# Projections that read one input joined into one stage, over one weight ring and four bank pairs

**Profile.** The page is one execution under the profiler, slowest core; times in us unless marked ns, Lnnn a source line. Parts: engine busy times, 40 slices in busy tenths (PEclk is TensorE's granted clock), DMA queues, the critical chain, the costliest instruction groups (busy, mean ns, idle before and its releaser), DMA issues. The chain is left out here.

```text
span 5690.8 us, 78492 instructions
## 1 busy us (share of the span) xinstructions
PE 4744.4 (83%) x32970; PEld 3211.1 (56%) x32970; DVE 1636.6 (29%) x3498; ACT 1026.9 (18%) x1749; POOL 195.1 (3%) x333
## 2 busy tenths in 40 slices
PE   6789999999977897867867899664599999999996
PEld 2356766676675444434543344222277777777775
DVE  0245565555551104322553100256200000000001
ACT  1223333333321104211122100101100000000001
POOL 0000010010110000000000000000000000000000
PEclk8799999999988998978988999877699999999998
DMA  9400000000001110011100122130277777777774
GB/s 412 176 27 17 26 26 22 20 26 26 9 30 52 37 67 5 30 38 41 33 5 30 66 74 93 54 130 22 84 301 293 281 286 281 273 284 293 276 293 161
DMA packets 86560, 668.09 MB, mean 117 GB/s; under 512 B 8800, under 2 KB 12128, under 8 KB 41568
## 3 DMA queue, kind: packets, MB, share of 16 engines
q1 hardware_dynamic: 80336, 641.80, 29.4%
q0 software_dynamic: 5904, 21.50, 1.0%
HBM read 630.49 MB, written 32.77 MB: 117 GB/s over the span
## 5 line engine op out<-in xcount | busy, mean ns | idle before, releaser
L2693 PEld LDWEIGHTS ps<-mr_xg,mr_up_ring 128*128 128x128 f32 x8448 | 991.8, 196 | 138.4 <-issue 138.4
L2693 PE MATMUL ps<-mr_xg,mr_up_ring 128*128 128x128 f32 x8448 | 995.4, 280 | 70.7 <-issue 69.4
L666 PE MATMUL ps<-u,dn_ring 128*128 128x256 f32 (+1 forms) x1536 | 588.6, 513 | 46.4 <-ACT dn_eg L939 39.3
L2747 DVE TENSOR_TENSOR mr_hidden<-mr_act,ps 128x256 f32<-128x256 f32 x144 | 57.4, 399 | 1482.1 <-ACT mr_act L2728 1482.1
L2705 PE MATMUL ps<-mr_down_ring,mr_hidden 128*128 128x512 f32 x1056 | 477.0, 592 | 0.0
L666 PEld LDWEIGHTS ps<-u,dn_ring 128*128 128x128 f32 x1536 | 274.4, 194 | 186.2 <-issue 102.0
L2181 PE MATMUL ps<-arena,ffn_ring 128*128 128x512 f32 x704 | 307.5, 598 | 29.1 <-DVE hidden L2335 15.2
L2728 ACT ACTIVATE mr_act<-ps 128x256 f32<-128x256 f32 x144 | 52.6, 366 | 1380.6 <-PE ps L2693 1380.6
L2705 PEld LDWEIGHTS ps<-mr_down_ring,mr_hidden 128*128 128x128 f32 x1056 | 189.6, 191 | 183.6 <-issue 183.6
L774 PE MATMUL ps<-dn_y,dn_xx 64*64 64x64 f32 x3840 | 241.2, 224 | 37.4 <-ACT dn_y L1009 37.1
L2181 PEld LDWEIGHTS ps<-arena,ffn_ring 128*128 128x128 f32 x704 | 133.8, 191 | 202.8 <-issue 179.4
(11 more groups left out here) (513 smaller groups left out, 5549.4 us busy)
## 6 DMA issues: line engine op xcount, KB each, us to landing
mr_up_ring<-moe_up SPq DMA_DIRECT2D x120, 2048.0 KB, 8.5
mr_down_ring<-moe_down SPq DMA_DIRECT2D x120, 1024.0 KB, 7.9
mod_ring<-mod_w SPq DMA_DIRECT2D x36, 2048.0 KB, 11.5
dn_ring<-dn_w SPq DMA_DIRECT2D x48, 512.0 KB, 3.5
mr_up_ring<-moe_up_narrow SPq DMA_DIRECT2D x24, 1024.0 KB, 4.8
ffn_ring<-ffn_up SPq DMA_DIRECT2D x22, 1024.0 KB, 4.7
mr_down_ring<-moe_down_narrow SPq DMA_DIRECT2D x24, 512.0 KB, 3.4
ffn_d_ring<-ffn_down SPq DMA_DIRECT2D x8, 1408.0 KB, 6.7
```

The source lines that it names most:

```text
L666: done = nc.tensor.matmul(k.ps[:, bank + b, 0:n], ring[:, i % RING, kt * P:(kt + 1) * P], u[:, kt, t0:t0 + n], start=(kt == 0), stop=(kt = ...
L2693: last = nc.tensor.matmul(k.ps[:, ch % 2, (m * width + f) * P:(m * width + f + 1) * P], up_ring[:, ch % UR, at * P:(at + 1) * P], xg[:, kt ...
L2747: nc.vector.tensor_tensor(hidden[:, ch % 2, 0:n], act_out[:, ch % 2, 0:n], k.ps[:, ch % 2, n:2 * n], ALU.mult).then_inc(h_ready, 1)
```

**Timings so far.**

- median of 3 runs: 5686.62 us (5684.95 to 5691.09)
- profiled execution, its own time: 5692.4 us
- its span in the trace: 5690.8 us
- TensorE (PE) busy: 4744.4 us, 83%
- VectorE (DVE) busy: 1636.6 us, 29%
- ScalarE (ACT) busy: 1026.9 us, 18%
- granted TensorE clock, mean: 0.914
- instructions in the trace: 78492
- attention projections, first to last matmul: 1984.5 to 2157.8 us
- mLSTM projections, first to last matmul: 2483.4 to 2652.7 us

**Reference program.**

```python
def project(u):                     # attention_mixer, u_lat 512 tokens, u_ctx 256 tokens
    p = u @ w_in
    q, k, v, z = jnp.split(p, ...)  # q and z 1024 wide, used for the 512 tokens; k and v 256 wide, for all 768
...
y_lat = finish(blocked_gqa(ql, k_all, v_all), zl)   # finish multiplies by silu(z)

p = u @ w_in                        # even_layer, the mLSTM part; each 512 wide
q_m = silu(depthwise_conv(p[..., OFF_MQ:OFF_MK], ...))
k_m = silu(depthwise_conv(p[..., OFF_MK:OFF_MV], ...))
v_m = p[..., OFF_MV:OFF_MO]
o_m = p[..., OFF_MO:OFF_MG]         # later through a sigmoid
kv_mc = uc @ w_in[:, OFF_MK:OFF_MO] # k and v also for the 256 tokens of the context
```

**Change tried.** A new helper `linears` takes a list of projections that read the same input. All their tiles are numbered through and written out one after another, with no loop and no stage boundary between projections. The ring has four slots, PSUM is used as four pairs of banks, and each pair has a counter of its own that says when it is free. The three attention projections become one stage, and the four of the mLSTM another. Other callers of `linear` are unchanged.

```diff
--- before.py
+++ after.py
@@ -436,6 +436,60 @@
             eng.wait_ge(taken, nt)
 
         block.vector(take) if on == "vector" else block.scalar(take)
+def linears(k, name, src, kt_n, jobs):
+    nc = k.nc
+    S = 4
+    steps, g = [], 0
+    for w, nt, spans, evacuate, on in jobs:
+        for t in range(nt):
+            steps.append((g, w, t, spans, evacuate, on))
+            g += 1
+    with ExitStack() as c:
+        sem = lambda n: c.enter_context(nc.semaphore(f"{name}_{n}"))
+        ring = c.enter_context(nc.sbuf_tensor(f"{name}_ring", [P, S, kt_n * P], FP32))
+        w_ready, free = [sem(f"w_ready{s}") for s in range(S)], [sem(f"free{s}") for s in range(S)]
+        tile_done = sem("tile_done")
+        block = c.enter_context(nc.Block())
+
+        @block.sync
+        def _(sp):
+            for g, w, t, _, _, _ in steps:
+                if g >= S:
+                    sp.wait_ge(tile_done, g + 1 - S)
+                sp.dma_start(ring[:, g % S, :], w[t]).then_inc(w_ready[g % S], 16)
+
+        @block.tensor
+        def _(pe):
+            for g, _, _, spans, _, _ in steps:
+                pe.wait_ge(w_ready[g % S], 16 * (g // S + 1))
+                if g >= S:
+                    pe.wait_ge(free[g % S], g // S)
+                for kt in range(kt_n):
+                    for b, (t0, n) in enumerate(spans):
+                        last = nc.tensor.matmul(k.ps[:, 2 * (g % S) + b, 0:n], ring[:, g % S, kt * P:(kt + 1) * P],
+                                                src(kt, t0, n), start=(kt == 0), stop=(kt == kt_n - 1))
+                last.then_inc(tile_done, 1)
+
+        def take(eng, engine):
+            for g, _, t, spans, evacuate, on in steps:
+                if on == engine:
+                    eng.wait_ge(tile_done, g + 1)
+                    evacuate(t, g % S, [k.ps[:, 2 * (g % S) + b, 0:n] for b, (_, n) in enumerate(spans)]).then_inc(free[g % S], 1)
+
+        @block.vector
+        def _(dve):
+            take(dve, "vector")
+            for s in range(S):
+                dve.wait_ge(free[s], (len(steps) - s + S - 1) // S)
+
+        @block.scalar
+        def _(act):
+            take(act, "scalar")
 
 
 def delta_gates(k, u):
@@ -1570,10 +1624,11 @@
         nc.vector.tensor_copy(tile(raw_k, t, 1, CTX), banks[0])
         return nc.vector.tensor_copy(tile(raw_k, t, MLAT, LAT), banks[1])
 
-    linear(k, "mq", k.io["l0_w_mq"], src, KT, PAIRS, lat, take_q)
-    linear(k, "mk", k.io["l0_w_mk"], src, KT, PAIRS, spans_of(TOK), take_k)
-    linear(k, "mv", k.io["l0_w_mv"], src, KT, PAIRS, spans_of(TOK), take_tile(k, "vector", mv))
-    linear(k, "mo", k.io["l0_w_mo"], src, KT, PAIRS, lat, take_tile(k, "scalar", mo, ACT.Sigmoid), on="scalar")
+    linears(k, "mlstm", src, KT, [
+        (k.io["l0_w_mq"], PAIRS, lat, take_q, "vector"),
+        (k.io["l0_w_mk"], PAIRS, spans_of(TOK), take_k, "vector"),
+        (k.io["l0_w_mv"], PAIRS, spans_of(TOK), take_tile(k, "vector", mv), "vector"),
+        (k.io["l0_w_mo"], PAIRS, lat, take_tile(k, "scalar", mo, ACT.Sigmoid), "scalar")])
 
 
 def mlstm_convolve(k, raw_q, raw_k, q, kk, acc):
@@ -3010,12 +3065,10 @@
                     norm_modulate(k, "n1", h, u, TOK, k.vec("norm_g1"),
                                   [(0, CTX, modulation(32, 1), modulation(24, 1)), (CTX, LAT, modulation(32, 0), modulation(24, 0))])
                     kv, q, z = sb2("att_kv", [P, 4, TOK]), sb2("att_q", [P, KT, LAT]), og[:, 0:KT, 0:LAT]
-                    linear(k, "att_kv", k.io["att_w_kv"], lambda kt, t0, n: u[:, kt, t0:t0 + n], KT, 4, spans_of(TOK),
-                           take_tile(k, "vector", kv))
-                    linear(k, "att_q", k.io["att_w_qz"][0:KT], lambda kt, t0, n: u[:, kt, t0:t0 + n], KT, KT, lat,
-                           take_tile(k, "vector", q), unroll=4)
-                    linear(k, "att_z", k.io["att_w_qz"][KT:2 * KT], lambda kt, t0, n: u[:, kt, t0:t0 + n], KT, KT, lat,
-                           take_tile(k, "scalar", z, ACT.Silu), unroll=4, on="scalar")
+                    linears(k, "att_in", lambda kt, t0, n: u[:, kt, t0:t0 + n], KT, [
+                        (k.io["att_w_kv"], 4, spans_of(TOK), take_tile(k, "vector", kv), "vector"),
+                        (k.io["att_w_qz"][0:KT], KT, lat, take_tile(k, "vector", q), "vector"),
+                        (k.io["att_w_qz"][KT:2 * KT], KT, lat, take_tile(k, "scalar", z, ACT.Silu), "scalar")])
                     tables = sb2("rope_sb", [P, 2 * LAT + P])
                     load(k, "rope_tables", tables[:, :], "rope")
                     rope = (tables[:, 2 * LAT:2 * LAT + P], tables[:, 0:LAT], tables[:, LAT:2 * LAT])
```

**Outcome.** Faster: a run takes 1.4% less time than it did.

The kernel after the change takes 5606.14 us (median of 4 runs, 5605.01 to 5609.69), against 5688.85 us for the kernel before in the same comparison (5684.95 to 5691.27). The ratio is 0.9856, with a 95% interval of 0.9839 to 0.9873. The gain is 83 us; 46 us had been forecast. The forecast of 5,640 us and its range (5,629 to 5,655 us) lie above the measured time.

What follows compares the result with a forecast made beforehand. The prediction took TensorE to bound the kernel where the change acts, and summed boundary waits, eviction waits and slow clock as 25.6 + 7 + 13 = 46 us. It expected 5,640 us, 5,629 to 5,655 us in 8 of 10 cases.

Steps and rivals of the forecast that it cites:

- Five waits at stage boundaries: Attention and mLSTM projections: TensorE's waits for the next ring's first weight tile, 4.9 to 5.3 us each, vanish wholly, 25.6 us.
- seven waits of a round for the evictions: Middle of each old projection stage: the wait for the last round's evictions goes, about 1 us in each, 7 us.
- The slow matmuls after each boundary: First matmuls after a boundary run at 1.2 GHz; five of seven projection stages should keep 2.4 GHz, about 13 us.
- The sum that ended with the touched stages: Joined attention and mLSTM projections: 25.6 + 7 + 13 = 46 us, all on the path, as nothing else runs beside them.
- added are unrolled instructions [...], which cost little: Two new stages: unrolled instructions and two more starting transfers cost little, as TensorE starts one tile per 4.6 to 7 us.
- Straight-line code that starves TensorE's sequencer: Joined stages: code fetched anew costs 2.5 us at each of 36 tiles, 90 us; kernel near 5,730 us; slower: 0.02.

**Why the prediction was right for the stages that it summed and wrong for the kernel.**

The kernel became 83 us faster, where 46 us had been forecast. The joined stages gave 50 us. Another 32 us came from the loop over the expert blocks, some 1,470 us later, whose source is the same: it went from 1504.7 to 1472.7 us, because the change moved its code against the blocks in which TensorE's instructions are fetched.

**Five waits at stage boundaries, forecast at 25.6 us, and seven waits of a round for the evictions, forecast at 7 us: right.** Before, TensorE stood idle for 32.6 us within the seven projections, and after the change for less than 0.1 us. The transfer for each tile is asked for three tiles ahead, and no wait for weights is left but the first of each stage.

**The slow matmuls after each boundary, forecast at 13 us: right.** TensorE's busy time for the same matmul instructions fell by 17.5 us, from 310.0 to 292.5 us, with the granted clock up from 0.95 and 0.93 to 0.99. Behind the five boundaries the first round of tiles had taken 13.9 us longer than the second round of the same projections; that is the forecast term. A second part isn't clock: a matmul of 512 columns is shown with 0.59 us though the next one starts 0.43 us after it in a full row, and at each of the 12 seams that went this 0.16 us, 1.9 us in all, was counted in full. The remaining 1.7 us lie in the first matmuls of the two joined stages, and why these were less slow than before stays open. The changed stages gained 50 us by the traces, where 46 had been forecast. With the expert loop put back to its old place in the code by 28 idle instructions (waits that are already met), the changed kernel took 5638.8 us, against 5684.3 us for the kernel before in the same comparison. That this lies 1 us from the forecast of 5,640 us is in part luck: these medians give 45.5 us for the joined stages, the traces 50.

**The sum that ended with the touched stages, and in it "added are unrolled instructions [...], which cost little": this step failed.** The prediction took the gain of the joined stages for the gain of the kernel, and had no term for stages whose source stays the same. It judged the added instructions by the pace of the tiles in the joined stages, "one tile per 4.6 to 7 us" (the traces show about 7 us, and 10.5 us where the context is included). What they changed lay further on. The diff put 740 more instructions of TensorE ahead of the expert loop, and with them moved the place where that loop lies against the blocks of 256 instructions in which code is fetched. This gave 32 of the 83 us. The loop of 1,647 instructions lay in eight blocks before and after, and its code was fetched anew at each of its 11 jumps back: TensorE stalled at the jump, and again at the next border between blocks. Before, 28 instructions stood between the loop's first matmul and that border, too few to cover the next fetch: TensorE stalled there at all 11 jumps, and waited 69.4 us for issue in total. After, it was 56 instructions, the second stall came at 9 of 11 jumps and was shorter, and the wait was 48.4 us; fewer slow matmuls after stalls gave 11 us more. The proof goes both ways. With 28 idle instructions ahead of the loop, the changed kernel had the loop's 1505 us back. With 228 in the old kernel, which puts the loop exactly two blocks ahead of its place in the changed one, the loop took 1472.6 us without any other change. That the shift brought a gain, and no loss, was luck of the count.

**Straight-line code that starves TensorE's sequencer, named as the strongest way to a slower end: it did not happen.** In the joined stages TensorE is busy for 153.35 of 153.4 us and for all of 139.1 us. No run shows the 2.5 us a tile that this way was priced with. Code fetched in order came in time; what stalled was the jump back of a long loop. The danger had been seen, but in the new straight-line code and not in the old loop behind it.

**A larger effect lay beside it.** Where the loop falls into seven blocks instead of eight it is not fetched again at all: both stalls go, the clock stays at 1.00 (2.4 GHz), and the loop takes 1404 to 1406 us, 99 to 100 us less than in the kernel before. The kernel before, with 36 idle instructions and nothing else, took 5588.1 us, less than the changed kernel's 5606.1 us. The attention joined alone took 5567.0 us, because its count of instructions happened to put the loop into seven blocks (the loop took 1404.3 us). And the whole change with 202 idle instructions took 5548.7 us.

**What to carry to other kernels.**

A change that adds or removes instructions moves every loop behind it. So compare the traces stage by stage over the whole kernel, and distrust a gain or loss in a stage whose source is the same: look there for idle time put down to issue after each jump back, and at the packets of the instruction queue. A long loop on one engine is worth placing on purpose: here 36 idle instructions under a wait that was there anyway took the kernel before from 5684.3 to 5588.1 us, 96 us, more than the change that was to be judged. Between projections that read one input, a shared ring and a counter for each bank pair take away the boundary, the wait of the round and the slow clock behind it, 50 us for 36 tiles here.

**What the runs showed of the hardware.**

- Code is fetched in packets of 16.4 KB, 256 instructions (4.41 MB in 269 packets). A loop of 1,647 instructions of TensorE over seven such blocks is kept between passes (165 to 169 packets in the whole run, about as many as TensorE's program has blocks). Over eight, with 33 or 61 instructions from its head to the first border, it is fetched anew, about nine packets for each jump (266 to 269). The Trainium skill says, on the page "Runtime: NRT & Kernel Launch" in the section on instruction fetch mechanics, that TensorE's instruction memory holds 128 KiB or 2,048 instructions, which is eight blocks, and in the same place that a taken branch to a target outside the current window of two blocks waits for a fetch. The runs fit the first statement, if one of the eight blocks is taken by the one fetched ahead, which was only argued. They don't agree with a window of two blocks on TensorE: a jump back over more than six blocks cost no fetch where the loop lay in seven.
- A jump to code that isn't held cost 2.8 to 4.3 us. The next border cost 1.6 to 4.5 us more where it came 28 instructions behind the first matmul, and 0.3 to 2.8 us or nothing where it came 56 behind.
- The first matmul instructions after such a stall often ran at half speed (1.2 GHz). In the kernel before, 14 of them took 3.2 to 3.4 us instead of 1.8 us at 5 of 11 jumps; over one such run the granted clock is 0.54, where it is 1.00 over one that took 1.8 us. The stalls ahead of the two kinds were alike (3.0 to 3.7 and 2.8 to 3.5 us), and what decides between them is not known. Of the 99 us that the loop lost in eight blocks in the kernel before, 69 us were idle time and 30 us matmuls that ran slower.
- With only four instructions of the loop in the eighth block, one of 11 jumps stalled in the profiled run, and four runs of the same kernel lay between 5557.6 and 5591.8 us. The time of this kernel scattered by 0.6%, where the one with eight idle instructions fewer scattered by 0.15%.
